# Reordering a four-mixer decoder trunk: input block in halves, two short-convolution groups beside the queries, gate scaling on ScalarE, attention begun earlier

**Profiler page.** One profiled execution on the slowest core, in us unless ns is written; L12 is line 12 of the kernel. 1 busy time (PEld: TensorE's weight loads), 2 busy tenths in 40 slices (PEclk: granted clock), 3 DMA queues, 4 the chain that ended last, 5 costly groups with the idle time before them and its releaser, 6 DMA issues.

```text
span 2379.4 us, 36977 instructions; the slowest of 8 cores (2370.9 to 2379.4 us)
## 1 busy us (share of the span) xinstructions
PE 2320.4 (98%) x11685; PEld 1092.1 (46%) x11914; DVE 1553.7 (65%) x2553; ACT 833.8 (35%) x1743; POOL 508.7 (21%) x525
## 2 busy tenths in 40 slices
PE   6999999999999999999999999999999999999998
PEld 2444444444444444444444444444444444444445
DVE  5177546999746654799965755599985775443124
ACT  3343554311142454522214355441115335422112
POOL 0133333000113334200012333400013333330000
PEclk9999999999999999999999999999999999999999
DMA  7043458533563337644355333854334434464333
GB/s 162 17 76 67 67 105 184 94 71 64 105 124 71 67 57 178 141 78 82 51 125 112 69 74 72 199 98 85 65 67 93 102 83 80 87 142 84 69 61 96
DMA packets 53580, 221.80 MB, mean 93 GB/s; under 512 B 5264, under 2 KB 9872, under 8 KB 42768
## 3 DMA queue, kind: packets, MB, share of 16 engines
q0 software_dynamic: 26928, 163.85, 38.8%
q1 hardware_dynamic: 26176, 55.15, 7.5%
q10 hardware_dynamic: 288, 0.42, 0.1%
HBM read 366.47 MB, written 16.78 MB: 161 GB/s over the span
## 4 chain that ended last, share of the span: by engine, by line
PE 87%; DVE 5%; issue 3%; ACT 2%; DMA 2%; POOL 1%; DVEq 0%; SPq 0%; ACTq 0%; POOLq 0%
PE psum L458 64%; PE psum L681 13%; PE psum L483 2%; DVE arena L1284 2%; PE psum L495 2%; PE psum L565 2%; DVE arena L1287 1%; PE psum L597 1%; DMA arena<-rope 1%; PE psum L614 1%; PE psum L588 1%; POOL arena L2008 1%; DMA arena<-x 1%; DMA y<-arena 0%; ACT arena L946 0%
## 5 line engine op out<-in xcount | busy, mean ns | idle before, releaser
L458 PE MATMUL psum<-arena 128*128 128x512 bf16 (+1 forms) x7943 | 1780.5, 378 | 17.0 <-DVE arena L1287 6.8
L458 PEld LDWEIGHTS psum<-arena 128*128 128x128 bf16 x8120 | 793.6, 98 | 934.0 <-issue 20.5
L1284 DVE SCALAR_TENSOR_TENSOR arena<-arena 128x1024 f32<-128x1024 bf16 (+4 forms) x664 | 642.9, 1000 | 56.3 <-ACT arena L896 22.2
L2008 POOL TENSOR_TENSOR arena<-arena 128x512 f32<-128x512 f32 (+3 forms) x324 | 398.2, 1234 | 747.4 <-DVE arena L1284 514.2
L1284 DVE SCALAR_TENSOR_TENSOR arena<-arena,psum 128x512 f32<-128x512 f32 (+1 forms) x288 | 196.7, 687 | 342.0 <-PE psum L458 242.0
L681 PE MATMUL psum<-arena 128*128 128x512 bf16 x1383 | 330.6, 379 | 1.3
L1287 DVE TENSOR_TENSOR arena<-psum,arena 128x512 bf16<-128x512 f32 (+1 forms) x288 | 198.2, 692 | 176.3 <-PE psum L458 118.0
L1052 ACT ACTIVATE arena<-psum 128x512 f32<-128x512 f32 x176 | 104.9, 597 | 460.4 <-PE psum L681 451.8
L681 PEld LDWEIGHTS psum<-arena 128*128 128x128 bf16 x1408 | 137.8, 98 | 166.1
L1287 DVE TENSOR_TENSOR arena<-arena 128x4 f32<-128x4 f32 (+7 forms) x314 | 168.5, 552 | 54.9 <-ACT arena L896 12.6
L1040 ACT ACTIVATE arena<-psum 128x512 f32<-128x512 f32 x192 | 114.1, 597 | 164.4 <-PE psum L458 162.8
(11 more groups left out here) (104 smaller groups left out, 1116.4 us busy)
## 6 DMA issues: line engine op xcount, KB each, us to landing
arena<-wgu POOLq DMA_DIRECT2D x44, 1024.0 KB, 7.7
arena<-win POOLq DMA_DIRECT2D x48, 768.0 KB, 7.2
arena<-win POOLq DMA_DIRECT2D x27, 1024.0 KB, 11.1
arena<-wdn POOLq DMA_DIRECT2D x32, 704.0 KB, 6.3
arena<-wbr POOLq DMA_DIRECT2D x16, 768.0 KB, 7.6
arena<-x SPq DMA_DIRECT2D x16, 512.0 KB, 13.2
arena<-wout POOLq DMA_DIRECT2D x8, 1024.0 KB, 13.0
xmid<-arena SPq DMA_DIRECT2D x16, 512.0 KB, 8.0
```

Source lines behind the costliest of these rows:

```text
L458: ins = pe.matmul(out, lhsT=w[:, k * width + lo:k * width + lo + 128], rhs=rhs(k), start=k == 0, stop=k == nk - 1)
L1284: return ve.scalar_tensor_tensor(out=out, in0=in0, scalar=scalar, in1=in1, op0=op0, op1=op1)
L2008: return po.tensor_tensor(out=out, in0=in0, in1=in1, op=op)
```

**Starting point.**

| | before |
|---|---|
| median of 3 runs | 2380.07 us (2378.5 to 2380.56) |
| the profiled execution's own time | 2380.44 us |
| its span, slowest core (core 0) | 2379.4 us |
| spans of the 8 cores | 2370.9 to 2379.4 us |
| granted TensorE clock, mean | 0.996 to 0.997 |
| busy: PE, DVE, ACT, POOL | 98%, 65%, 35%, 21% |
| PE busy in 0 to 18 us | 3.12 us |
| PE busy in 18 to 36 us | 14.72 us |
| PE busy in 150 to 200 us | 46.77 us |

**Computes.**

```python
xn = rmsnorm(x, norm_mix[l])
proj = xn @ w_in[l]
z_a, z_b, q, k, v, z_d, z_g = jnp.split(proj, PROJ_SPLITS, axis=-1)
# gating: u * (causal 128x128 matrix per group applied to layernorm(v))
y_a = spatial_gating(jax.nn.gelu(z_a), ...)
# a * sigmoid(gate), depthwise conv of 31 taps, layernorm, silu
y_b = conformer_conv(z_b, ...)
# window 128, 8 query heads, 2 key heads, sinks
y_c = sliding_window_attention(rotary(q), rotary(k), v, attn_sinks[l])
# B * conv3(C * h)
y_d = short_gated_conv(z_d, sc_w[l])
branch = each of y_a, y_b, y_c, y_d through its w_branch[l]   # 512 -> 1024
merged = sum over the mixers of sigmoid(z_g) * branch
x = x + merged @ w_out[l]
hn = rmsnorm(x, norm_ffn[l])
gate, up = jnp.split(hn @ w_gate_up[l], 2, axis=-1)
x = x + (jax.nn.silu(gate) * up) @ w_down[l]
# after both layers
return rmsnorm(x, norm_final)
```

**Change tried.**

- The first block of x is loaded, squared, normalised and scaled in two halves of 256 columns (pieces 0 and 2; piece 1 is the second block, whole), and the first GLU matmuls run by halves. A weight load waits for the first x, the next half of x for the first. Only the identity part of the constants is loaded early; the rest lands later at another address.
- Short convolution group 1 moves from among the gate v tiles to among the queries.
- The gate's scaling moves from VectorE to ScalarE as `vhat = gv * r + (-mean * r)`; the bias is made on GpSimd.
- The mixing matmuls go block 0 first, and the first attention step stands before the last three mixing matmuls of block 1. The merge's first steps wait by block.
- In passes 0 and 1 the rope tables of the next pass are loaded ahead of the last store of x. In pass 3 two of the four final pairs move by one query.
- ScalarE's part of a short group is split into a copy and a tap (`short_copy`, `short_tap`), and in group 0 the second copy moves ahead of a tap; this part of the diff is left out below, as are ScalarE's squares by halves.

```diff
@@ -428,9 +428,16 @@
 
-    def x_in(H, b, k):
+    def piece(H, i):
+
+        if H or i == 1:
+            return i, 0, NB
+        return 0, i // 2 * 256, 256
+
+    def x_in(H, i, k):
+        b, c0, n = piece(H, i)
         if b == 0:
-            return xs[:, k, :]
+            return xs[:, k, c0:c0 + n]
         return xs0[:, k, :] if H == 0 else xs1[k // 4][:, k % 4, :]
...
@@ -468,10 +475,27 @@
 
-        def norm1_part(b, k):
-            p = take(("n1", 0, b), ("n1_ln", 0, b)) if k == 0 else banks.place[("n1", 0, b)]
-            pe.wait_ge(*ev("n1_sq", 0, b, k))
-            pe.matmul(bank(p), lhsT=onesb, rhs=HB[hb.at(("n1", 0, b, k))], start=k == 0, stop=k == 7).then_inc(*done("n1_s", b, k))
+        def norm1_part(i, k):
+            n = piece(0, i)[2]
+            p = take(("n1", 0, i), ("n1_ln", 0, i)) if k == 0 else banks.place[("n1", 0, i)]
+            pe.wait_ge(*ev("n1_sq", 0, i, k))
+            pe.matmul(bank(p, (n,)), lhsT=onesb, rhs=HB[hb.at(("n1", 0, i, k))][:, 0:n], start=k == 0, stop=k == 7).then_inc(*done("n1_s", i, k))
+
+        def glu_half(c, h):
+            w = weight(0, "cf0")
+            o = c * 2048
+            n = slice(h * 256, h * 256 + 256)
+            if h == 0:
+                take(("glu_g", 0, c, 0), ("glu_s", 0, c, 0))
+                take(("glu_a", 0, c, 0), ("glu_y", 0, c, 0))
+            for name, lo in (("glu_g", 128), ("glu_a", 0)):
+                p = bank(banks.place[(name, 0, c, 0)])
+                for k in range(8):
+                    if c == 0 and lo:
+                        pe.wait_ge(*ev("n1_x", 0, 2 * h, k))
+                    ins = pe.matmul(p[:, n], lhsT=w[:, o + k * 256 + lo:o + k * 256 + lo + 128], rhs=XN[0][:, k, n], start=k == 0, stop=k == 7)
+                if h:
+                    ins.then_inc(*done(name, 0, c, 0))
 
...
@@ -623,14 +647,14 @@
         def merge(H, j, b, ni):
-            y, ready = ((yA, ("mix_y", H, 3, 1)), (yD, ("sc_y", H, 3, 1)), (yC, ("cl_y", H, b, 3)))[ni]
+            y, ready = ((yA, ("mix_y", H, 3, b)), (yD, ("sc_y", H, 3, b)), (yC, ("cl_y", H, b, 3)))[ni]
             if b == 0 and ni == 0:
...
                 pe.wait_ge(*w_ev(H, "b%d" % (j // 2)))
-            if j == 0 and (b == 0 or ni == 2):
+            if j == 0:
                 pe.wait_ge(*ev(*ready))
...
@@ -717,9 +741,13 @@
             pe.wait_ge(*ev("w0a"))
-            glu(0, 0, 0, 0)
+            glu_half(0, 0)
+            for k in range(8):
+                norm1_part(2, k)
+            glu_half(0, 1)
             pe.wait_ge(*w_ev(0, "cf0"))
-            glu(0, 1, 0)
+            glu_half(1, 0)
+            glu_half(1, 1)
             for i, k0 in enumerate(range(0, 31, 8)):
...
@@ -762,25 +790,27 @@
                     query_turn(H, i - 1)
+                if i == 3:
+                    short(H, 1, 0)
+                if i == 6:
+                    short(H, 1, 1)
             gate_v(H, 0)
             query_turn(H, 7)
-            for ti in range(1, 4):
+            for ti in range(1, 8):
                 gate_v(H, ti)
-            short(H, 1, 0)
-            for ti in range(4, 8):
-                gate_v(H, ti)
-            short(H, 1, 1)
+                if ti > 6:
+                    mix(H, ti - 7, 0)
+            mix(H, 1, 0)
             short(H, 2, 0)
-            for g in range(2):
-                for b in range(2):
-                    mix(H, g, b)
+            mix(H, 2, 0)
+            mix(H, 3, 0)
+            mix(H, 0, 1)
             short(H, 2, 1)
-            for g in range(2, 4):
-                for b in range(2):
-                    mix(H, g, b)
+            attend(H, 0)
+            for g in range(1, 4):
+                mix(H, g, 1)
             short(H, 3, 0)
             short(H, 3, 1)
-            attend(H, 0)
             for j in range(8):
...
@@ -980,6 +1018,14 @@
             ac.activation(out=s, in_=bank(banks.at(("gv", H, ti))), func=AF.Gelu).then_inc(*done("gv_g", H, ti))
+
+        def gate_scale(H, ti):
+            if ti == 0 and H:
+                for j in (4, 5):
+                    ac.wait_ge(*ev("xst%d" % j, H - 1, 1))
+            ac.wait_ge(*ev("gv_n", H, ti))
+            ac.activation(out=vhat[:, ti, :], in_=FA[fa.at(("gv", H, ti))], func=AF.Identity, bias=gst[:, ti, 10:11],
+                          scale=gst[:, ti, 9:10]).then_inc(*done("gv_v", H, ti))
 
...
@@ -1131,21 +1187,27 @@
                     query(H, i)
-            for ti in range(4):
+                if i in (3, 6):
+                    short(H, 1, i // 6)
+            for ti in range(8):
                 gate_v(H, ti)
-            short(H, 1, 0)
-            for ti in range(4, 8):
-                gate_v(H, ti)
-            short(H, 1, 1)
+                if ti > 1:
+                    gate_scale(H, ti - 2)
+            gate_scale(H, 6)
+            gate_scale(H, 7)
             short(H, 2, 0)
             short(H, 2, 1)
+            soft(H, 0, 0)
+            soft(H, 0, 1)
             short(H, 3, 0)
...
                 j, b = divmod(u, 2)
-                soft(H, u, 0)
+                if u:
+                    soft(H, u, 0)
                 merge(H, j, b, 0)
-                soft(H, u, 1)
+                if u:
+                    soft(H, u, 1)
                 merge(H, j, b, 1)
...
@@ -1653,10 +1712,13 @@
                 n1_scale(0, 0, k)
+            diagonal(1)
+            for k in range(8):
+                n1_scale(0, 2, k)
             glu_edge(0)
-            diagonal(1)
             glu(0, 0, 0)
             glu(0, 1, 0)
+            constants()
             diagonal(2)
...
@@ -1715,54 +1777,33 @@
                 query_c(H, i - 1)
-                if H == 3 and i in (2, 3, 5, 6):
-                    final_pair((i + 1) % 3, FIN[(i + 1) // 3])
+                if H == 3 and i in (2, 3, 6, 7):
+                    final_pair(i % 2, FIN[1 + i // 6])
+                if i in (3, 6):
+                    short(H, 1, i // 6)
             query_put(H, 6)
+            query_c(H, 7)
             gate_stats(H, 0)
-            query_c(H, 7)
             gate_stats(H, 1)
-            gate_scale(H, 0)
             query_put(H, 7)
-            gate_stats(H, 2)
-            gate_scale(H, 1)
-            gate_stats(H, 3)
-            gate_scale(H, 2)
-            short_edge(H, 1, 0)
-            short_mul(H, 1, 0)
-            gate_scale(H, 3)
-            short_keep(H, 1, 0)
-            short_taps(H, 1, 0)
-            short_out(H, 1, 0)
-            short_edge(H, 1, 1)
-            gate_stats(H, 4)
-            gate_stats(H, 5)
-            gate_scale(H, 4)
-            gate_stats(H, 6)
-            gate_scale(H, 5)
-            gate_stats(H, 7)
-            gate_scale(H, 6)
-            short_mul(H, 1, 1)
-            gate_scale(H, 7)
-            short_keep(H, 1, 1)
-            short_taps(H, 1, 1)
-            short_out(H, 1, 1)
-            short_edge(H, 2, 0)
-            short_mul(H, 2, 0)
-            short_keep(H, 2, 0)
-            short_taps(H, 2, 0)
-            for g in range(2):
-                for b in range(2):
-                    mix(H, g, b)
-            short_out(H, 2, 0)
+            for ti in range(2, 8):
+                gate_stats(H, ti)
+            mix(H, 0, 0)
+            mix(H, 1, 0)
+            short(H, 2, 0)
+            mix(H, 2, 0)
+            mix(H, 3, 0)
+            mix(H, 0, 1)
             short(H, 2, 1)
-            for g in range(2, 4):
-                for b in range(2):
-                    mix(H, g, b)
+            soft_max(H, 0)
+            for g in range(1, 4):
+                mix(H, g, 1)
             short(H, 3, 0)
...
                 j, b = divmod(u, 2)
-                soft_max(H, u)
+                if u:
+                    soft_max(H, u)
                 merge(H, j, b, 0)
...
@@ -1978,10 +2019,11 @@
             src = weight_src(0, "cf0")
+            po.wait_ge(*ev("x0", 0))
             po.dma_start(out=W[0][:, 0:2048], in_=src[:, 0:2048]).then_inc(*landed("w0a"))
-            po.wait_ge(*ev("xa4"))
+            po.wait_ge(*ev("w0a"))
             po.dma_start(out=W[0][:, 2048:4096], in_=src[:, 2048:4096]).then_inc(*landed("w0", 0, "cf0"))
-            po.wait_ge(*ev("xb2"))
+            po.wait_ge(*ev("x2", 1))
             load(0, "cf1")
...
@@ -2024,6 +2066,9 @@
             tt(gst[:, ti, 9:10], gst[:, ti, 8:9], mhalf, ALU.pow).then_inc(*done("gv_p", H, ti))
+            po.wait_ge(*ev("gv_p", H, ti))
+            po.tensor_scalar(out=gst[:, ti, 10:11], in0=gst[:, ti, 6:7], scalar1=gst[:, ti, 9:10], scalar2=-1.0, op0=ALU.mult, op1=ALU.mult).then_inc(
+                *done("gv_n", H, ti))
 
...
@@ -2099,22 +2144,19 @@
             query_sum(H, 6)
+            load(H, "g0")
+            query_sum(H, 7)
             load(H, "sc3")
             gate_root(H, 0)
-            query_sum(H, 7)
-            for ti in range(1, 6):
-                gate_root(H, ti)
-            for ti in range(6, 8):
+            for ti in range(1, 8):
                 gate_root(H, ti)
```

(79 more changed lines are left out.)

**After the run.** Change in run time: -0.62%.

| | before | after |
|---|---|---|
| median | 2379.28 us (4 executions) | 2363.86 us (2363.13 to 2364.61, 4 executions) |
| span of the slowest core in the profiled execution | 2379.4 us | 2362.1 us |
| spans of the 8 cores | 2370.9 to 2379.4 us | 2359.3 to 2362.1 us |
| waits of TensorE of all kinds after the first GLU matmul, slowest core | 19.7 us | 7.2 us |

The ratio is 0.9938, 95% interval 0.992 to 0.9955: 15.4 us, or 0.65%, faster. (The last row adds the waits listed for that core, without those of the input's squares and of the first GLU; it sets core 0 before against core 1 after. On core 1 before they are 14.8 us.) Medians and ratios in this document leave out executions in which one die (cores 0 to 3 or 4 to 7) took clearly longer at a lowered clock, and a profile in which one die's clock was lowered is read on the other.

A forecast was written before the change was run, and what follows sets the result against it. TensorE, busy 98% of the span, was taken to bound the kernel, so only idle time and the slow start could be won. The terms: -2.5 - 3 - 2 - 3.5 - 2 + 3 = -10, so 2370 us, range 2362 to 2380.

The forecast's parts named there:

- The start by halves: At the kernel's start: with half a block of x, scaling begins before 21.13 us and the convolutions, begun at 33.97, some 2.5 us earlier.
- the diagonal that the forecast named: At the start: a second 4.2 us diagonal now stands ahead of the second half of x's first block.
- Waits behind VectorE in pass 0: First half sequence: scaling on ScalarE and two short groups among the queries remove about 3 of 3.8 us of waits.
- The rope tables: Second half sequence: a 4.1 us wait for a table landing in 22.62 us; issued before the last store, gives back 2.
- The first attention transposes: Attention turns: four waits for the first softmax, 3.7 us; first scores ahead of six groups of work win 3.5.
- The query turn: Last half sequence: its 2.9 us wait shrinks by 2, as the short group gives ScalarE room before the gate.
- New waits: 3 us lost to a longer gate chain (VectorE, GpSimd, ScalarE) and less work between last short group and its merge.

**Why the prediction was right, and where it was not.**

Forecast were 2370 us and measured 2363.86, a gain of 15.4 us where 10 were forecast. **The main cause is the new program of the mixers. From the first key turn to the first feed-forward matmul, over the four passes, a core took 1263.3 us before and 1254.8 or 1255.9 after, 7.4 to 8.5 less. Three parts make this, and they pay only together: the gate's scaling on ScalarE, short group 1 beside the queries, and the new order of the mixing (by blocks, with a short group between) with what goes with it.** With the scaling put back on VectorE the kernel took 2377.0 us, and with short group 1 put back among the gate tiles 2380.4; each of the two alone on the kernel before took 2386.2 and 2383.6, against 2377.8; the two without the new mixing order took 2378.0, against 2379.4. The rest of the gain is the order of the rope tables, 4 to 5 us on the slowest core, and the start, about 2.

- **TensorE is busy 98% of the time and its matmul columns stay the same, so only its idle time can be won.** Right. Its waits after the start fell from 19.7 us on the slowest core and 14.8 on core 1 to 7.2. To that comes the clock: idle time was priced at its length, and waits of 2.0 and 4.1 us in pass 1 cost 1.8 and 2.8 us more at 1.2 GHz.
- **The start by halves, 2.5 us.** Right. The convolutions begin 2.7 us sooner in the mean of eight cores (0.7 to 3.8 on the same core), and with the start put back the kernel took 2365.4 us, 1.6 to 2.4 more. The first scaling came 9 us sooner; what held the second half was its late load, and not the diagonal that the forecast named.
- **Waits behind VectorE in pass 0, 3 us of 3.8.** The size was nearly right: 3.4 of the 3.8 us went, and the pass's stretch fell by 4.3, with 0.6 of it at the transposes. The reason was too short. Scaling on ScalarE and the short group beside the queries were to do it by themselves; as a pair they shorten pass 0 by 2.4 us and lengthen passes 1 and 2 by 1.4 each, and each alone costs time.
- **The rope tables, 2 us.** The mechanism was right, the term mis-sized. Issuing the tables ahead of the last store was worth 4 us alone on the kernel before (2374.4 against 2378.5) and 5 in the changed kernel (2369.0 with the order put back). The term counted half of the wait of 4.1 us, and not the 2.8 that the clock took after it. Nor was it read that the time is the slowest core's, and that this wait and its clock, 6.9 us, were what set core 0 (2379.4 us) apart from cores 1, 2, 5 and 6 (2370.9 to 2371.6).
- **The first attention transposes, 3.5 us, by scores moved ahead.** The size was right and the reason wrong: all 3.7 us went, but with the scores alone put back the kernel took 2363.0 us, and only 0.9 returned. Nor was it the scaling's leaving VectorE: with scaling and short group moved and the old mixing order the waits are 3.9 us. The new order of the mixers had taken them already; the early scores are worth nothing measurable here.
- **The query turn, 2 us.** Mis-sized. TensorE waits there 2.7 us in the mean of eight cores before and 1.6 after, but part of that has moved to a wait for weights just ahead; the two together fell from 3.5 to 2.7 us, by 0.8. On core 0 the wait at the turn is 3.2 us where it was 2.9.
- **New waits, 3 us the other way.** They did not come. Only 0.4 us behind VectorE show. The fear behind it, a longer chain from VectorE by GpSimd to ScalarE, was sound: with scaling on ScalarE alone it made a 1.2 us wait at the mixing, with a 3.0 us one behind it, and the clock at 0.68 over 10 us. In the changed kernel no matmul waits for the scaling.

So the forecast was 6.1 us off by the rope tables, 2 to 3 us too small, and by the mixers: 3 for pass 0, 3.5 for the transposes and 2 for the query turn, less 3 for new waits, are 5.5 us where 7.4 to 8.5 came. That it was no further off is in part luck, as the two errors at the query turn and in the new waits have opposite signs, and the parts on which it counted for pass 0 and the transposes would not have brought their terms without the new order. Not told apart: how the 7 us between old and new mixing order divide among the order itself, the merge's waits by block and ScalarE's split of copy and tap. Nor was the new mixing order tried with neither of the other two parts.

**What to carry to other kernels.**

A part of a change that costs time by itself can be needed by the whole: here two parts that lost 6 and 8 us alone were both needed for a gain of 8, so a part should also be tried by taking it out of the whole, and not only by adding it to the old kernel. Where a time is the slowest core's, look first at what sets that core apart: here a load that the next stage needed soon stood behind a store that nobody waited for. And price a wait of TensorE with the clock behind it.

**What the runs showed that was not expected.**

- In pass 1 of the kernel before, a single wait of 2.0 us on cores 3 and 4 was followed by 3.4 us at 1.2 GHz, and one of 4.1 us on core 0 came with 6.8; a wait of 2.2 us on core 7 was followed by none, and the 1.9 us wait in pass 0 by a fall on one core of eight. On core 4 pass 1 was 324.1 us against core 1's 320.3: the wait's 2.0 and 1.8 more. But the fall in pass 0 cost core 6 nothing: the pass took 323.4 us as elsewhere, as the waits behind VectorE that followed were 1.5 us shorter.
- Which core is slowest in the kernel before changes from one execution to the next, and some core is behind nearly every time: 2377.5 us slowest and 2372.9 median core over 11 executions of the kernel before, 2373.3 and 2372.2 over 8 with the tables issued sooner.
- ScalarE's scaling of a 128x512 tile takes 0.81 us against VectorE's 0.56. On the kernel before this move alone cost 8 us; in the new order the kernel needs it, as with the scaling back on VectorE it took 2377.0 us in place of 2363.9 and the mixing waited for VectorE again.
